# Feed-forward down-projection: row tiles outermost, every row tile and weight split in two halves

### What is the reference?

```python
def _swiglu(h, w_gate, w_up, w_down):           # h: 512 x 1024, FFN_DIM = 2816
    return (jax.nn.silu(h @ w_gate) * (h @ w_up)) @ w_down
```

### What was edited?

The loop over row tiles becomes the outer one and runs into all eight banks. Every row tile and all of `w_down` are split. A weight piece is now two row tiles of all 1024 columns (eleven pieces of 2048 elements in place of sixteen of 1408). The last four row tiles go output by output. The splits of the first three pieces of `w_down` move into the loop of the gate and up projections, and the high half of row tile kt goes to `TMP_R` (kt 0) or to one of eight places in `H_R`, reused once a pair of row tiles is done (`down_used`); the low half is written over the row tile.

```diff
-    for m in range(8):
+    for j in range(FT // 2):
         split.append(len(pieces))
-        linear(("fd", m), "ffn_w_down", 0, FT, 128 * m, 128 * m + 128, ("yf", m))
-        tiles.append(("yf", m))
+        early = 2 * j < FT - DOWN_LATE
+        pieces.append(("ffn_w_down", 0, 2 * j, 2 * j + 2, 0, D, ("down", j) if early else ("yf", 7)))
+    tiles.extend(("yf", m) for m in range(8))
...
-        FF_HIGH = ((0, 4, H_R[:, 0:2048]), (4, 8, H_R[:, 2048:4096]), (8, FT_SPLIT, A_R[:, 4096:4096 + 512 * (FT_SPLIT - 8)]))
-        FF_LOW = A_R[:, 8192:8192 + T * FT_SPLIT]
+        FF_LOW = A_R[:, 8192:8192 + T * FT]
+        def ff_high(kt):
+            return TMP_R[:] if kt == 0 else H_R[:, T * ((kt - 1) % 8):T * ((kt - 1) % 8) + T]
...
-        W_AT = [(6144, 14336, 16384), (19456, 4096, 6144), (5632, 19456), (14336, 16384, 18432)]
+        W_AT = [(6144, 14336, 16384), (19456, 4096, 6144), (4096, 6144, 19456), (14336, 16384, 18432)]
...
+        def wait_used(eng, name):
+            if name[0] == "down":
+                eng.wait_ge(sem("down_used"), name[1] + 1)
+            else:
+                wait_written(eng, name)
...                                                        # wait_high_free
-            if last in STAGE_PIECES[stage]:
-                wait_written(eng, pieces[split_pieces[last]][6])
+            if last in STAGE_PIECES[stage] or (stage == 2 and last in STAGE_PIECES[1]):
+                wait_used(eng, pieces[split_pieces[last]][6])
...                                                        # TensorE
-            for m in range(8):
-                b = claim(("yf", m))
-                for kt in range(FT_SPLIT, FT):
-                    wait_weight(pe, ("fd", m), kt)
-                    if m == 0:
-                        wait_drained(pe, ("u", kt))
-                    mm(b, weight(("fd", m), kt), FF[:, kt, :], kt == FT_SPLIT, False)
-                wait_split(("fd", m))
-                for i, (k0, k1, hi) in enumerate(FF_HIGH):
-                    if m == 0:
-                        pe.wait_ge(sem("ff_low"), i + 1)
-                    for kt in range(k0, k1):
-                        x = [hi[:, T * (kt - k0):T * (kt - k0) + T], FF_LOW[:, T * kt:T * kt + T]]
-                        ins = three(b, split_weight(("fd", m), kt, 0, 128), x, False, kt == FT_SPLIT - 1)
-                done(ins, ("yf", m))
+            def down(m, kt, b):
+                k = STAGE_PIECES[2][0] + kt // 2
+                c = D * (kt % 2) + 128 * m
+                return three(b, [high(k)[:, c:c + 128], low(k)[:, c:c + 128]],
+                             [ff_high(kt), FF_LOW[:, T * kt:T * kt + T]], kt == 0, kt == FT - 1)
+            bs = [claim(("yf", m)) for m in range(8)]
+            for kt in range(FT - DOWN_LATE):
+                if kt % 2 == 0:
+                    pe.wait_ge(sem("low_made"), STAGE_PIECES[2][0] + kt // 2 + 1)
+                pe.wait_ge(sem("ff_low"), kt + 1)
+                for m in range(8):
+                    i = down(m, kt, bs[m])
+                if kt % 2:
+                    i.then_inc(sem("down_used"), 1)
+            pe.wait_ge(sem("low_made"), STAGE_PIECES[2][-1] + 1)
+            pe.wait_ge(sem("ff_low"), FT)
+            for m in range(8):
+                for kt in range(FT - DOWN_LATE, FT):
+                    i = down(m, kt, bs[m])
+                done(i, ("yf", m))
...                                                        # ScalarE
                 for k in (2 * n + 3, 2 * n + 4):
-                    if k < FT:
-                        split(k0 + k)
+                    split(k0 + k)
+            def make_ff_high(kt):
+                wait_drained(act, ("u", kt))
+                if kt >= 9:
+                    act.wait_ge(sem("down_used"), (kt - 8) // 2 + 1)
+                nc.scalar.activation(ff_high(kt), FF[:, kt, :], ACT.Copy).then_inc(sem("ff_high"), 1)
+            make_ff_high(0)
             wait_written(act, ("u", FT - 1))
+            for kt in range(1, 6):
+                make_ff_high(kt)
             k0 = STAGE_PIECES[2][0]
-            split(k0)
-            wait_drained(act, ("u", FT_SPLIT - 1))
-            for a, b, hi in FF_HIGH:
-                nc.scalar.activation(hi, A_[:, 8192 + T * a:8192 + T * b], ACT.Copy).then_inc(sem("ff_high"), 1)
-            split(k0 + 1)
+            for j in range(8):
+                split(k0 + j + 3)
+                make_ff_high(2 * j + 6)
+                make_ff_high(2 * j + 7)
             for m in range(8):
                 copy_out(("yf", m), YO[:, m, :])
-                if m + 2 < 8:
-                    split(k0 + m + 2)
...                                                        # VectorE
             for n in range(FT // 2):
-                if 2 * n + 3 < FT:
-                    split(k0 + 2 * n + 3)
+                split(k0 + 2 * n + 3)
                 for m in (2 * n, 2 * n + 1):
                     wait_written(dve, ("u", m))
                     wait_drained(dve, ("g", m))
                     drain(V_.tensor_tensor(FF[:, m, :], FF[:, m, :], bank(("u", m)), ALU.mult), ("u", m))
-                if 2 * n + 4 < FT:
-                    split(k0 + 2 * n + 4)
+                split(k0 + 2 * n + 4)
+            def make_ff_low(kt):
+                dve.wait_ge(sem("ff_high"), kt + 1)
+                V_.tensor_tensor(FF_LOW[:, T * kt:T * kt + T], FF[:, kt, :], ff_high(kt).bitcast(f32),
+                                 ALU.subtract).then_inc(sem("ff_low"), 1)
+            for kt in range(6):
+                make_ff_low(kt)
             k0 = STAGE_PIECES[2][0]
-            split(k0)
-            for i, (a, b, hi) in enumerate(FF_HIGH):
-                dve.wait_ge(sem("ff_high"), i + 1)
-                V_.tensor_tensor(FF_LOW[:, T * a:T * b], A_[:, 8192 + T * a:8192 + T * b], hi.bitcast(f32),
-                                 ALU.subtract).then_inc(sem("ff_low"), 1)
-            for k in range(1, 8):
-                split(k0 + k)
+            for j in range(8):
+                split(k0 + j + 3)
+                make_ff_low(2 * j + 6)
+                make_ff_low(2 * j + 7)
```

More of the change, by code:

```diff
@@ L33 @@
 FT = FFN // 128
-FT_SPLIT = FT // 2
+DOWN_LATE = 4
 E, EF = 8, 3584
@@ L293, in build @@
         TMP = sb("TMP", T)
+        tmp_end = nc.sbuf_base
         FLAGS = sb("FLAGS", E, i32)
@@ L304, in build @@
         LO = over("W_LO", SLOTS * PIECE, raw_end - 4 * SLOTS * PIECE)
+        TMP_R = over("TMP_R", T, tmp_end - 4 * T)
         XH = over("XH", KT * 256, h_end - 4 * KT * T)
@@ L387, in build @@
         HH = [view(A_R, at, KT, T) for at in (10240, 0, 10240)]
-        FF_HIGH = ((0, 4, H_R[:, 0:2048]), (4, 8, H_R[:, 2048:4096]), (8, FT_SPLIT, A_R[:, 4096:4096 + 512 * (FT_SPLIT - 8)]))
-        FF_LOW = A_R[:, 8192:8192 + T * FT_SPLIT]
-        STAGE_PIECES = [range(0, 9), range(9, 9 + FT), range(9 + FT, 17 + FT), range(17 + FT, 29 + FT)]
-        W_AT = [(6144, 14336, 16384), (19456, 4096, 6144), (5632, 19456), (14336, 16384, 18432)]
+        FF_LOW = A_R[:, 8192:8192 + T * FT]
+        def ff_high(kt):
+            return TMP_R[:] if kt == 0 else H_R[:, T * ((kt - 1) % 8):T * ((kt - 1) % 8) + T]
+        STAGE_PIECES = [range(0, 9), range(9, 9 + FT), range(9 + FT, 20 + FT), range(20 + FT, 32 + FT)]
+        W_AT = [(6144, 14336, 16384), (19456, 4096, 6144), (4096, 6144, 19456), (14336, 16384, 18432)]
         ACC = view(H_, 2048, KT, 256)
@@ L504, in _ @@
                 if n >= SLOTS:
-                    wait_written(sp, pieces[n - SLOTS][6])
+                    wait_used(sp, pieces[n - SLOTS][6])
                 if n == 2:
```

### What does the profiler show before the change?

The page is one execution under the profiler, slowest core; times in us unless marked ns, Lnnn a source line. Parts: engine busy times, 40 slices in busy tenths (PEclk is TensorE's granted clock), DMA queues, the critical chain, the costliest instruction groups (busy, mean ns, idle before and its releaser), DMA issues.

```text
span 2584.1 us, 26885 instructions
## 1 busy us (share of the span) xinstructions
PE 2363.0 (91%) x10416; PEld 1748.4 (68%) x10417; DVE 1399.6 (54%) x1295; ACT 1099.1 (43%) x1022; POOL 0.2 (0%) x4
## 2 busy tenths in 40 slices
PE   7998999999999989867897979998979798899996
PEld 2854464378876549535786867887868687688785
DVE  2424753432220062654786855565868687366685
ACT  2324211332220142232675744455757576354573
POOL 0000000000000000000000000000000000000000
PEclk9999989999999999888898989999989899899998
DMA  8130421422212423102596955665969698366593
GB/s 337 45 114 33 163 98 65 163 83 97 88 70 76 158 98 123 74 15 84 191 375 233 375 198 187 223 226 216 377 234 368 237 368 309 122 222 226 214 374 114
DMA packets 67809, 476.15 MB, mean 184 GB/s; under 512 B 7312, under 2 KB 8464, under 8 KB 12048
## 3 DMA queue, kind: packets, MB, share of 16 engines
q1 hardware_dynamic: 66560, 471.33, 48.3%
q10 hardware_dynamic: 1040, 2.10, 0.2%
HBM read 472.35 MB, written 1.05 MB: 183 GB/s over the span
## 4 chain that ended last, share of the span: by engine, by line
PE 46%; issue 3%; DVE 2%; ACT 2%; DVEq 0%; ACTq 0%
PE PS L544 44%; PE PS L941 1%; DVE W_LO L1842 1%; ACT W_HI L1340 0%; ACT L1375 0%; ACT AREA L1394 0%; ACT AREA L1375 0%; DVE X L1499 0%; DVE H L1494 0%; DVE AREA L1876 0%; DVE AREA L1834 0%; DVE AREA L1916 0%; PE PS L1009 0%; ACT AREA L1372 0%; DVE H L1820 0%
## 5 line engine op out<-in xcount | busy, mean ns | idle before, releaser
L1842 DVE TENSOR_TENSOR W_LO<-RAW,W_HI 128x2048 fp32r<-128x2048 f32 x336 | 766.0, 2291 | 226.4 <-ACT W_HI L1340 225.6
L1340 ACT ACTIVATE W_HI<-RAW 128x2048 fp32r<-128x2048 f32 x336 | 641.2, 1915 | 262.2 <-PE PS L544 258.9
L544 PE MATMUL PS<-W_HI,XH 128*128 128x512 f32 x1120 | 451.0, 403 | 54.6 <-issue 46.3
L544 PE MATMUL PS<-W_LO,XH 128*128 128x512 f32 x1120 | 443.9, 396 | 0.0
L544 PE MATMUL PS<-W_HI,XL 128*128 128x512 f32 x896 | 355.1, 396 | 0.0
L544 PE MATMUL PS<-AREA_R 128*128 128x512 f32 (+2 forms) x896 | 320.9, 362 | 8.2 <-DVE H_R L1478 5.2
L544 PEld LDWEIGHTS PS<-W_HI,XH 128*128 128x128 f32 x1120 | 215.1, 192 | 103.0 <-issue 54.4
L544 PE MATMUL PS<-AREA 64*128 64x128 f32 (+6 forms) x1264 | 211.0, 361 | 65.3 <-issue 41.2
L1485 DVE TENSOR_TENSOR W_LO<-RAW,AREA_R 128x2048 fp32r<-128x2048 f32 (+3 forms) x51 | 108.9, 2140 | 266.7 <-ACT AREA_R L1118 266.6
L544 PE MATMUL PS<-H_R,AREA_R 128*128 128x512 f32 (+2 forms) x656 | 252.2, 384 | 0.0
L544 PEld LDWEIGHTS PS<-W_LO,XH 128*128 128x128 f32 x1120 | 215.5, 192 | 43.5
(11 more groups left out here) (198 smaller groups left out, 2180.1 us busy)
## 6 DMA issues: line engine op xcount, KB each, us to landing
RAW<-stream_dram SPq DMA_DIRECT2D x433, 1024.0 KB, 4.9
RAW<-stream_dram SPq DMA_DIRECT2D x16, 704.0 KB, 4.2
X<-x_dram ACTq DMA_DIRECT2D x1, 2048.0 KB, 29.3
CONST<-const_dram SPq DMA_DIRECT2D x1, 1632.0 KB, 12.5
RAW<-stream_dram SPq DMA_DIRECT2D x2, 768.0 KB, 7.9
out_dram<-X SPq DMA_DIRECT2D x1, 1024.0 KB, 4.5
PARAM<-param_dram SPq DMA_DIRECT2D x1, 762.5 KB, 4.3
RAW<-stream_dram SPq DMA_DIRECT2D x1, 512.0 KB, 3.8
```

The lines of the kernel that those rows point to most:

```text
L544: return nc.tensor.matmul(out, lhsT, rhs, start=start, stop=stop)
L1340: nc.scalar.activation(HI[:, q % SPLITS * PIECE:(q % SPLITS + 1) * PIECE], slot(n), ACT.Copy).then_inc(sem("hi_made"), 1)
L1842: V_.tensor_tensor(LO[:, l0:l0 + PIECE], slot(n), HI[:, q % SPLITS * PIECE:(q % SPLITS + 1) * PIECE].bitcast(f32), ALU.subtract).then_inc( ...
```

### How long did it take before?

| what | value |
|---|---|
| median of 3 runs | 2585.25 us (2580.66 to 2586.41) |
| span of the profiled execution, first to last instruction | 2584.1 us |
| mean granted TensorE clock | 0.950 |
| TensorE busy | 2363.0 us (91%) |
| VectorE busy | 1399.6 us (54%) |
| ScalarE busy | 1099.1 us (43%) |
| HBM read | 472.35 MB, 183 GB/s over the span |

### What was expected?

The prediction took TensorE as the bound in the feed-forward layer: 15.7 us saved, less 5.1 of idle start and 1.4 of lowered clock, gives 9.2 us gained. It forecast 2576 us, range 2571 to 2583.

### What happened to the run time?

The kernel needs nearly the same time, 0.30% less.

| | before | after |
|---|---|---|
| median of 20 runs | 2586.27 us (2579.51 to 2591.94) | 2576.99 us (2570.43 to 2584.95) |
| ratio to before, 95% interval | | 0.9970 (0.9959 to 0.9981) |
| span of the profiled execution | 2584.1 us | 2571.9 us |
| down-projection, from ScalarE's release by the last up-projection to its copy of the last output | 754.50 to 890.07: 135.6 us | 748.80 to 875.92: 127.1 us |

A forecast was written before the change was run, and what follows sets the result against it.

The forecast's parts named there:

- 15.7 us of that for the 88 unsplit ones: Down-projection: turning 88 unsplit products into split ones saves 88 x 0.178 = 15.7 us of TensorE time.
- TensorE would wait 5.1 us at the start: Start of the down-projection: first matmul needs row tile 0's low half, about 759.4 against 754.30, 5.1 us idle.
- the later pieces would come in time: Inside the down-projection: later splits have two weight pieces, over 20 us of matmuls, in hand, so no waits.
- the passes of ScalarE and VectorE stay about the same in bytes: Feed-forward layer: loads, passes and output copies stay about the same in bytes; no time charged.
- the lowered clock: Behind the idle start of the down-projection: 1.4 us added, from 16 matmuls taking 8.53 us instead of 7.13.
- 9.2 had been forecast: Down-projection's net gain: 15.7 - 5.1 - 1.4 = 9.2 us, with nothing behind the stage swallowing it.
- The path to a slower end: Down-projection: TensorE waits some 5 us at each of eight later weight pieces, ending near 2615 us; chance of slower 0.06.

### Why the prediction held, and which term was off

The main cause is the price of the products in the down-projection. An unsplit float32 matmul takes 0.858 us of TensorE, the three split ones in its place 0.680, and TensorE was the bound in this stage. The prediction made 15.7 us of that for the 88 unsplit ones. With the change's start put in order, so that TensorE never waits, the stage took 119.84 us against 135.57 before: 15.73 less. With ten of the row tiles put back to unsplit products in the new order, 80 products, it took 14.4 us more than with the change, 0.18 us for each; that whole kernel lost 6 (by the spans) to 8 us (by the medians) more than its stage explains, and why stays open. Order, banks and the size of the weight pieces had no part that shows. The Trainium skill says in FP8 and Floating Point Precision, TensorE Precision Notes, that a true FP32 matmul makes four passes through the array, which against three would be a ratio of 0.75; the traces show 0.680/0.858 = 0.79, near it, and it is the measured durations that give 15.7 us.

The prediction held that TensorE would wait 5.1 us at the start, for ScalarE's copy and VectorE's subtraction of a whole weight piece and then of row tile 0. It waited 5.15 us, behind just that chain. The piece in front is not needed until row tile 4, so the wait is one of order alone: with the piece moved behind the halves of the first row tiles, and row tile 0's halves made after the last up-projection, the wait was 1.65 us, and with row tile 0's halves made during the last up-projection it was gone.

The prediction held that the later pieces would come in time. They did: TensorE had no gap behind the first, and ScalarE waited 7.93 us or more in each round for TensorE. It also held that the passes of ScalarE and VectorE stay about the same in bytes. That was wrong: row tiles and weights are now split in full and not by half, and ScalarE was busy for 1116.3 us in place of 1099.1, VectorE for 1419.3 in place of 1399.6. It cost nothing, as both engines waited for TensorE in this stage.

The term that was mis-sized is the lowered clock. The prediction added 1.4 us, taken from a group of 16 unsplit matmuls behind an idle stretch of 6.21 us that took 8.53 us in place of 7.13. Measured: 2.1 us. The kernel with no gap took 119.84 us, the changed one 127.12; the difference of 7.28 less the wait of 5.15 is 2.1. The rows agree: ten matmuls started 0.43 us apart in place of 0.23. In the group that the prediction borrowed from, the clock came back after about 3 us of work, here after about 4: there it was low from 913.9 to 920.8 us and the work began at 917.89, here from 751.3 to 758.1 with the work from 753.85. The shorter wait ended sooner after the fall, so more of the work fell into the low stretch. The mechanism was right, its size depends on how long TensorE works at half clock, and that differed. The Trainium skill, in TensorE: Matmul & The Clock Gate, Wait — 56ns, not 53.3ns?, puts matmuls of 512 columns 426.7 ns apart at 1.2 GHz and 215.7 at 2.4. At a granted clock of 0.50 the trace agrees with 0.427 us; at 1.00 it shows 0.227, and the measurement decides.

In sum the stage gave 135.57 - 127.12 = 8.45 us, where 9.2 had been forecast, and the whole kernel 0.3% (0.19% to 0.41%), 5 to 11 us. The forecast of 2576 us met a median of 2576.99. That it came so near is partly luck: of the 9.28 us between the medians the stage gave 8.45, and the 20 runs of either kernel lie 12 to 15 us apart. The path to a slower end, near 2615 us, a wait of TensorE at each of eight later pieces, was not seen.

One thing the prediction did not speak of: two executions of the same code can differ by as much as the change is worth. One profiled pair differed by 5.8 us ahead of the changed code, 4.1 of them in a stretch of 67 us where the granted clock from 200 to 230 us was 0.83 in one and 1.00 in the other. A gain of 8 us is read from the stage in a trace, or from many runs, not from two spans.

### What carries over to other kernels?

Where TensorE is the bound and the other engines wait, a float32 product in three split matmuls is worth their work: 0.178 us of 0.858 per tile, for passes on ScalarE and VectorE that cost no time here. When the first consumer of a stage needs a half made by an engine in program order, look at what stands ahead of it in that engine's queue; here one piece not needed for some 20 us cost 5.4 us of the 15.7 won, and row tile 0's halves, made after the last up-projection, another 1.9. A wait of TensorE that brings the clock down is dearer than its own length, so a first gap is worth cutting even if it can't be closed: cutting it from 5.15 to 1.65 us won 5.4 us.

### What did the runs show of the hardware?

- A gap of 1.65 us left the granted clock at 1.00; one of 5.15 us, in the same place ahead of the same matmuls, brought it to 0.50, and it stayed there for about 4 us of matmuls, 2.1 us lost.
- The length of a gap alone does not decide: near the end of the kernel before, the clock fell to 0.50 for about 3 us, beginning 1.4 us behind a gap of 1.84 us, while behind a gap of 1.97 us elsewhere it stayed at 1.00.
- At half clock split matmuls of 512 columns started 0.427 us apart, at full clock 0.227 us: a little less than twice as fast.
- The same instructions ahead of the change ended after 266.06 us in one execution and 260.27 us in another, with granted clocks of 0.83 and 1.00 in a part of that stretch.
